# Layer 1's modulation computed on POOL during the attention of layer 0

## The diff under test

Layer 1's modulation is taken out of the experts' stage. POOL makes the products of all 16 blocks during layer 0's attention, in chains of seven operations a block (two halves of four rows), into seven accumulators. TensorE adds up each block's partitions by three matmuls with one column of ones, put between given units of the attention; their results stand in unused columns of PSUM. ScalarE copies the 48 columns out, TensorE transposes them to 48 rows in the output projection, POOL adds the bias, the rows go to DRAM, and one DMA spreads the 6144 values over all partitions, after the first two experts' weights in the queue. The scaling of the compressed probabilities moves from POOL to VectorE. The norm gains are all loaded ahead of the experts. Some semaphores are merged.

```diff
+def ada_sum_units():
+    return [2 * (b + 1) for b in range(5)] + [14, 20, 26, 30, 34, 40, 44, 48, 54, 58, 62]
+ADA_STEPS, ADA_ACCS = 7, 7
+SUM_COL = 448
...
+        next_acc = [ada_acc[:, i, :] for i in range(2)] + [mods[:, i * ADA_W:(i + 1) * ADA_W] for i in range(5)]
+        mod_cols = ada_acc[:, 0, 0:ADA_COLUMNS]
+        mod_rows, mod_bias = ada_acc[0:ADA_COLUMNS, 0, P:2 * P], ada_acc[0:ADA_COLUMNS, 0, 2 * P:3 * P]
...
+            def next_loads(first, end):
+                for b in range(first, end):
+                    for half in range(2):
+                        if b:
+                            sp.wait_ge(sem("next_chain"), ADA_STEPS * (b - 1) + (ADA_STEPS if half else 3))
+                        rows = slice(half * KD // 2, (half + 1) * KD // 2)
+                        sp.dma_start(ada_buf[:, rows, :], ada_rows[1, :, rows, b * ADA_W:(b + 1) * ADA_W])\
+                          .then_inc(sem(f"next_loaded_{half}"), 16)
...
                 if l == 0:
 
                     sp.wait_ge(sem("ffn_gate"), 1)
+                    sp.wait_ge(sem("mods_stored"), 16)
+                    sp.dma_start(mods[:, :], mods_dram.to_broadcast([P, ADA_COLS])).then_inc(sem("mods_1"), 16)
                 with sp.Fori(1, EXPERTS // 2) as i:
-                    if l == 0:
-                        ada_load(1, ada_buf[:, :, :], i - 1, "next", i - 1)
                     for u in range(2):
                         expert_load(l, i * 2 + u, u, i * 2 + (u - 1), i * 2 + (u - 1))
-                if l == 0:
-                    ada_load(1, ada_buf[:, :, :], ADA_BLOCKS - 1, "next", ADA_BLOCKS - 1)
...
             sp.wait_ge(sem("ada_read_a"), ADA_BLOCKS // 2 + GRANT)
-            sp.dma_start(gain_tile[1], norm_ffn_gain[0:1, :].to_broadcast([P, D])).then_inc(sem("norm_gain"), 16)
-
+            next_loads(0, 1)
             sp.wait_ge(sem("proj0_ready"), 4 * NT)
             for a in range(2):
                 sp.dma_start(w1[:, a, :, :], nsa_cmp_w1[0, a].rearrange("(m p) n -> p m n", p=P)).then_inc(sem("w1"), 16)
+            next_loads(1, 3)
             sp.wait_ge(sem("cmp_pe"), HIDDEN)
             sp.dma_start(w_out[0], nsa_w_out[0].rearrange("(k p) n -> p k n", p=P)).then_inc(sem("w_out_loaded"), 16)
+            next_loads(3, ADA_BLOCKS)
+            sp.wait_ge(sem("next_chain"), ADA_STEPS * ADA_BLOCKS)
...
+            sp.wait_ge(sem("mod_cols"), 1)
+            sp.dma_start(mod_bias, ada_b[1:2, :].rearrange("o (c n) -> (o c) n", n=P)).then_inc(sem("mod_bias"), 16)
+            sp.wait_ge(sem("mod_rows"), 2)
+            sp.dma_start(mods_dram.rearrange("o (c n) -> (o c) n", n=P), mod_rows).then_inc(sem("mods_stored"), 16)
             moe_loads(0)
...
+            def next_products():
+                pool.wait_ge(sem("ada_mods"), ADA_BLOCKS + GRANT)
...
+                for b in range(ADA_BLOCKS):
+                    acc = next_acc[b % ADA_ACCS]
+                    if b >= ADA_ACCS:
+                        pool.wait_ge(sem("next_summed"), b - ADA_ACCS + 1)
+                    for half in range(2):
+                        k = half * KD // 2
+                        rows = ada_buf[:, k:k + 4, :]
+                        factor = cond[:, KD + k:KD + k + 4].rearrange("p (k o) -> p k o", o=1).to_broadcast([P, 4, ADA_W])
+                        pool.wait_ge(sem(f"next_loaded_{half}"), 16 * b + 16)
+                        link(pool.tensor_tensor(rows, rows, factor, ALU.mult))
+                        link(pool.tensor_tensor(rows[:, 0:2, :], rows[:, 0:2, :], rows[:, 2:4, :], ALU.add))
+                        if half == 0:
+                            link(pool.tensor_tensor(acc, rows[:, 0, :], rows[:, 1, :], ALU.add))
+                        else:
+                            link(pool.tensor_tensor(acc, acc, rows[:, 0, :], ALU.add))
+                            link(pool.tensor_tensor(acc, acc, rows[:, 1, :], ALU.add))
...
-            for t in range(NT):
-                pool.wait_ge(sem("pc_factor"), t + 1)
-                heads = pc[:, t, :].rearrange("p (h c) -> p h c", c=NC)
-                pool.tensor_tensor(heads, heads, cmp_r(t).rearrange("p (h o) -> p h o", o=1).to_broadcast([P, HEADS, NC]), ALU.mult)\
-                    .then_inc(sem("pc_ready"), 1)
+            next_products()
+
+            pool.wait_ge(sem("mod_rows"), 1)
+            pool.wait_ge(sem("mod_bias"), 16)
+            pool.tensor_tensor(mod_rows, mod_rows, mod_bias, ALU.add).then_inc(sem("mod_rows"), 1)
             norm_shift(1)
...
+            def next_sum(b):
+                n = ADA_UNIT[b]
+                pe.wait_ge(sem("next_chain"), ADA_STEPS * (b + 1))
+                for i in range(COLS_PER_BLOCK):
+                    col = SUM_COL + COLS_PER_BLOCK * b + i
+                    ins = pe.matmul(ps[:, 6 + (n // 2) % 2, col:col + 1], next_acc[b % ADA_ACCS][:, i * P:(i + 1) * P], ones[:, 0:1],
+                                    start=False, stop=True, skip_group_check=True)
+                ins.then_inc(sem("next_summed"), 1)
...
                 if n >= 4:
                     weighted_values(n - 4)
+                    for b in range(ADA_BLOCKS):
+                        if ADA_UNIT[b] == n - 4:
+                            next_sum(b)
             pe.wait_ge(sem("oT_ready"), NT * PAIRS)
-            out_project(0)
+            out_project(0, next_rows)
...
-                dve.scalar_tensor_tensor(out=r, in0=r, scalar=cs[:, C_ROWOK + t:C_ROWOK + t + 1],
-                                         in1=gates[:, t * 48:t * 48 + HEADS], op0=ALU.mult, op1=ALU.mult).then_inc(sem("pc_factor"), 1)
+                link(dve.scalar_tensor_tensor(out=r, in0=r, scalar=cs[:, C_ROWOK + t:C_ROWOK + t + 1],
+                                              in1=gates[:, t * 48:t * 48 + HEADS], op0=ALU.mult, op1=ALU.mult))
+                dve.tensor_tensor(heads, heads, over_slots(r), ALU.mult).then_inc(sem("pc_ready"), 1)
...
-                        if l == 0 and u == 0:
-                            ada_block("next", ada_buf, 0, i, i + ADA_BLOCKS, i + ADA_BLOCKS)
```

More of the change, by code:

```diff
@@ L60 @@
 assert ADA_FIRST * ADA_W >= SC_M + D and ADA_FIRST % 2 == 0
+ADA_COLUMNS = ADA_COLS // P
+COLS_PER_BLOCK = ADA_W // P
+def ada_sum_units():
+    return [2 * (b + 1) for b in range(5)] + [14, 20, 26, 30, 34, 40, 44, 48, 54, 58, 62]
+ADA_UNIT = ada_sum_units()
+ADA_STEPS, ADA_ACCS = 7, 7
+SUM_COL = 448
 GRANT = 1
@@ L157, in build_trunk @@
         hf_dram = [nc.dram_tensor(f"hf_{l}", (SEQ, D), F32).ap() for l in range(LAYERS)]
+        mods_dram = nc.dram_tensor("mods_1", (1, ADA_COLS), F32).ap()
         z_dram = [nc.dram_tensor(f"z_{l}", (2 * SEQ, D), F32).ap() for l in range(LAYERS)]
@@ L191, in build_trunk @@
         hTk = hT[:, :].rearrange("p (k s) -> p k s", k=KD)
-        gain_tile = [hT[:, 0:D]] + 3 * [ada_buf[:, :, :].rearrange("p k n -> p (k n)")[:, 0:D]]
+        gain_tile = [hT[:, 0:D]] + [ada_buf[:, :, :].rearrange("p k n -> p (k n)")[:, i * D:(i + 1) * D] for i in range(3)]
+        next_acc = [ada_acc[:, i, :] for i in range(2)] + [mods[:, i * ADA_W:(i + 1) * ADA_W] for i in range(5)]
+        mod_cols = ada_acc[:, 0, 0:ADA_COLUMNS]
+        mod_rows, mod_bias = ada_acc[0:ADA_COLUMNS, 0, P:2 * P], ada_acc[0:ADA_COLUMNS, 0, 2 * P:3 * P]
         ssq, rstd, eps = small[:, 0:4], small[:, 4:8], small[:, 104:105]
@@ L317, in expert_load @@
                     sp.wait_ge(sem(f"gu_{l}"), before)
-                sp.dma_start(parts[0], gate_rows[:, row, :, :]).then_inc(sem(f"wg_{l}_{u}"), 16)
-                sp.dma_start(parts[1], up_rows[:, row, :, :]).then_inc(sem(f"wu_{l}_{u}"), 16)
+                sp.dma_start(parts[0], gate_rows[:, row, :, :]).then_inc(sem(f"wgu_{l}_{u}"), 16)
+                sp.dma_start(parts[1], up_rows[:, row, :, :]).then_inc(sem(f"wgu_{l}_{u}"), 16)
                 if y_before is not None:
@@ L322, in expert_load @@
                 sp.dma_start(parts[2], down_rows[:, row, :, :]).then_inc(sem(f"wd_{l}_{u}"), 16)
+            def next_loads(first, end):
[6 more added lines that the diff above has]
+                          .then_inc(sem(f"next_loaded_{half}"), 16)
             def moe_loads(l):
-                sp.wait_ge(sem("w_out_used"), NT * (l + 1))
+                sp.wait_ge(sem("y_taken"), 2 * NT * (l + 1))
                 sp.dma_start(arena[:, R_W:R_B].rearrange("p (k e) -> p k e", k=KD),
@@ L340, in moe_loads @@
                     sp.wait_ge(sem("ffn_gate"), 1)
+                    sp.wait_ge(sem("mods_stored"), 16)
+                    sp.dma_start(mods[:, :], mods_dram.to_broadcast([P, ADA_COLS])).then_inc(sem("mods_1"), 16)
                 with sp.Fori(1, EXPERTS // 2) as i:
-                    if l == 0:
-                        ada_load(1, ada_buf[:, :, :], i - 1, "next", i - 1)
                     for u in range(2):
                         expert_load(l, i * 2 + u, u, i * 2 + (u - 1), i * 2 + (u - 1))
-                if l == 0:
```

(85 more changed lines are left out.)

## The program it belongs to

```python
cond = jax.nn.silu(c)
for i in range(DEPTH):
    mod = cond @ ada_w[i] + ada_b[i]
    sh_m, sc_m, g_m, sh_f, sc_f, g_f = jnp.split(mod[:, None, :], 6, axis=-1)
    hm = rms_norm(x, norm_mix_gain[i]) * (1.0 + sc_m) + sh_m
    y = nsa_mixer(hm, ...) if i % 2 == 0 else mlstm_mixer(hm, ...)
    x = x + g_m * y
    hf = rms_norm(x, norm_ffn_gain[i]) * (1.0 + sc_f) + sh_f
    x = x + g_f * moe_ffn(hf, router_w, router_b, moe_w_gate[i], moe_w_up[i], moe_w_down[i])
```

## Where the time went without the edit

| | |
|---|---|
| time, median of 3 | 2161.26 us |
| the profiled execution | 2151.02 us, span 2148.9 us |
| TensorE busy (share of span) | 1649.9 us (77%) |
| VectorE | 633.1 us (29%) |
| ScalarE | 350.7 us (16%) |
| POOL | 226.3 us (11%) |
| DMA, bytes moved | 542.65 MB, mean 253 GB/s |

### One profiled run, no edit

The page is one execution under the profiler, slowest core; times in us unless marked ns, Lnnn a source line. Parts: engine busy times, 40 slices in busy tenths (PEclk is TensorE's granted clock), DMA queues, the critical chain, the costliest instruction groups (busy, mean ns, idle before and its releaser), DMA issues.

```text
span 2148.9 us, 18745 instructions
## 1 busy us (share of the span) xinstructions
PE 1649.9 (77%) x6611; PEld 817.2 (38%) x6611; DVE 633.1 (29%) x1295; ACT 350.7 (16%) x862; POOL 226.3 (11%) x301
## 2 busy tenths in 40 slices
PE   1898799998577776778674399998857877877872
PEld 0444677765223232323231145445523332333330
DVE  5775686632322222121211300013240010010102
ACT  1222465531000000000000111122100000000000
POOL 1100000001111111111100100010111111111100
PEclk9998699997699888889887689999769999998996
DMA  9632200002699999999996620020359999999985
GB/s 336 218 127 79 79 1 1 1 1 107 262 390 403 415 398 407 395 416 398 413 400 245 241 97 0 10 78 0 133 238 400 419 405 407 411 399 406 405 327 233
DMA packets 124067, 542.65 MB, mean 253 GB/s; under 512 B 20250, under 2 KB 57403, under 8 KB 72564
## 3 DMA queue, kind: packets, MB, share of 16 engines
q1 hardware_dynamic: 113300, 525.21, 61.5%
q0 software_dynamic: 10720, 16.82, 2.1%
HBM read 536.46 MB, written 23.86 MB: 261 GB/s over the span
## 4 chain that ended last, share of the span: by engine, by line
PE 55%; DMA 30%; DVE 6%; SPq 4%; issue 2%; ACT 1%; POOL 1%; POOLq 0%; DVEq 0%; ACTq 0%
DMA area<-in_moe_w_up 24%; PE ps L759 15%; PE ps L780 6%; PE ps L845 5%; PE ps L717 5%; PE ps L590 4%; PE ps L673 4%; PE ps L704 4%; PE ps L828 3%; DMA ada_bias<-in_ada_b 2%; PE ps L686 2%; SPq L318 1%; SPq L301 1%; DVE ada_acc L1283 1%; PE ps L578 1%
## 5 line engine op out<-in xcount | busy, mean ns | idle before, releaser
L759 PE MATMUL ps<-area,hT 128*64 128x512 f32 x2144 | 555.2, 677 | 171.8 <-DMA area<-in_moe_w_up 169.8
L759 PEld LDWEIGHTS ps<-area,hT 128*64 128x64 f32 x2144 | 188.9, 156 | 494.8 <-issue 487.3
L1606 DVE TENSOR_TENSOR hT<-hT,ps 128x256 f32<-128x256 f32 x67 | 28.2, 421 | 840.4 <-ACT hT L1130 840.4
L780 PE MATMUL ps<-area,hT 128*64 128x512 f32 x1072 | 245.7, 598 | 2.1 <-issue 1.6
L780 PEld LDWEIGHTS ps<-area,hT 128*64 128x64 f32 x1072 | 87.7, 138 | 145.6 <-issue 145.6
L1130 ACT ACTIVATE hT<-ps 128x256 f32<-128x256 f32 x67 | 25.7, 383 | 687.2 <-PE ps L759 687.2
L547 PE MATMUL ps<-ada_acc,ones 128*128 128x384 f32 x64 | 39.9, 717 | 109.1 <-DVE ada_acc L1283 109.1
L845 PE MATMUL ps<-area,hT 128*128 128x512 f32 x256 | 112.1, 600 | 0.0
L717 PE MATMUL ps<-area,hT 128*128 128x512 f32 x256 | 110.4, 593 | 1.2 <-ACT hT L1217 0.8
L484 POOL COPY row_cur<-slot_row 128x1 int32 (+1 forms) x67 | 13.0, 194 | 884.3 <-DVE hn L1615 884.3
L1283 DVE SCALAR_TENSOR_TENSOR ada_acc<-ada_buf,cond,ada_acc 128x384 f32<-128x384 f32 x168 | 104.0, 619 | 5.9
(11 more groups left out here) (261 smaller groups left out, 1608.6 us busy)
## 6 DMA issues: line engine op xcount, KB each, us to landing
area<-in_moe_w_gate SPq DMA_DIRECT2D x67, 2048.0 KB, 14.8
area<-in_moe_w_up SPq DMA_DIRECT2D x67, 2048.0 KB, 18.6
area<-in_moe_w_down SPq DMA_DIRECT2D x67, 2048.0 KB, 10.3
ada_buf<-in_ada_w SPq DMA_DIRECT2D x24, 1536.0 KB
arena<-in_ada_w SPq DMA_DIRECT2D x8, 1536.0 KB
area<-in_mlstm_w_in SPq DMA_DIRECT2D x3, 4096.0 KB, 14.8
area<-in_nsa_w_in SPq DMA_DIRECT2D x8, 920.0 KB, 14.4
area<-in_nsa_cmp_w SPq DMA_DIRECT2D x2, 2048.0 KB, 11.2
```

Source lines behind the costliest of these rows:

```text
L759: ins = pe.matmul(ps[64 * h:64 * h + 64, 0, :].rearrange("p (m n) -> p m n", m=2), xbT[u if x is None else x][:, k % 4, k // 4, :], w_gu(u ...
L780: ins = pe.matmul(ps[64 * half:64 * half + 64, 4, :], hidT[:, k % 2, k // 2, :], w_dn(u)[:, k, half * 512:(half + 1) * 512], start=(k == 0 ...
```

## On the chip

New time over old: 1.0188, so slower.

The changed kernel takes 2202.99 us (median of 4 runs, 2197.33 to 2204.63), the kernel before in the same comparison 2162.3 us: a ratio of 1.0188, 95% interval 1.0162 to 1.0214. So it is slower, by 1.9%; whether by more than 2% the interval leaves open. The profiled execution has a span of 2200.3 us, 51.4 us more than before.

What follows compares the result with a forecast made beforehand. DMA at 402 to 409 GB/s was taken to bound layer 0's experts, and TensorE was 99% busy in the attention. The terms -69 + 8 + 10 - 2 = -53 us gave 2108 us, between 2085 and 2138.

Steps and rivals of the forecast that it cites:

- POOL is idle there too: In layer 0's attention, POOL was taken as free for the products: 14 us a block, 220 us for 16 blocks.
- so no column sum should wait: POOL's products would end near 410 us and the attention at 469, so TensorE's column sums would not wait.
- That TensorE, 99% busy, sets the pace of the attention: In layer 0's attention, TensorE was taken as 99% busy, while DMA and POOL were idle.
- The rival: Early attention: POOL and VectorE slow each other by half, a block takes 21 us, time 2178 us; chance of slower 0.07.
- When POOL's stream runs: POOL's products would start near 170 us, lose some 15 behind the compression weights, and end near 410; attention ends at 469.
- The experts of layer 0, -69 us: Layer 0's experts, DMA-bound, would lose the 69 us by which they exceeded layer 1's: 568.9 against 499.8 us.
- the 17 us: End of layer 0's experts: last down waits for last bias row, eight VectorE sums and a column sum; within the 69 us.
- The broadcast load of the modulation rows, +8 us: Loading 3.1 MB of modulation rows would be paid back at 405 GB/s: 8 us.
- The 48 column matmuls, +10 us: In the attention, TensorE's 48 one-column matmuls, bound by weight loads, would add 48 x 0.2 = 10 us.
- The scaling of the compressed probabilities on VectorE instead of POOL, -2 us: At 234 to 245 us, moving this scaling to VectorE would save some 2 us of hops.
- Store, bias and transpose hidden under the output projection: Storing, adding the bias and the transpose would hide under the output projection, with no term in the sum.

## Looking back

### Why the prediction was wrong

It gave 2108 us, between 2085 and 2138, with a chance of 0.90 for faster. The time is 2202.99 us against 2162.3: slower by 1.9%. The failed step is that work put on the idle POOL beside a busy attention costs nothing but its end time ("POOL is idle there too", "so no column sum should wait"): the sum had no term for what POOL's instructions do to VectorE's. They cost 98 us.

- **The main cause.** POOL's products, 112 instructions of 1 to 2.75 us, keep VectorE out for whole instructions at a time. With the products left out and the loads and column sums kept, the attention started 31.2 us earlier and was 66.9 us shorter: they cost 98 us. The 128x128 TENSOR_SCALAR that scales the probabilities took 1384 ns on the mean instead of 344, the two-element one before the exponential 586 instead of 169. Two of the one kind (128 to 512 elements a partition, by the tile) and one of the other stand in each of the attention's 64 units (one tile of tokens, one head), and the exponential and the transposes wait on them: ScalarE's waits for the two-element one rose from 24 to 104 us. POOL's instructions alone, added to the kernel before, made its attention 121.7 us longer. Cut into four pieces each, with POOL busy longer, they cost 27 us in all, 11.8 of which TensorE spent waiting for late products, and the kernel took 2126.87 us, 1.2% less than before.
- **That TensorE, 99% busy, sets the pace of the attention.** Right for the kernel before the change and with the products left out (100 us busy of 100). It gave no margin, though: VectorE stood at 79.68 us of 100, and up to three waits of up to 2.75 us each, in a unit that took 1.7 us at the start of the attention, were past it. With POOL at work VectorE was busy 53.09 of 57 us from 283 to 340 us and 57.09 of 60 from there to 400: it set the pace. What had to be read was which VectorE instructions there go from SBUF to SBUF, not its busy share.
- **The rival.** The forecast's own strongest way to the other side named POOL and VectorE slowing each other by half, with the last column sum 55 us late and 15 us more for VectorE's own steps, for 2178 us. The place was right and the form was not: POOL hardly slowed (a block took its 12.6 us through most of the attention and 14 were forecast), nor did late column sums make the loss (TensorE waited under 1 us for POOL's products); VectorE bore it, by a factor of 4.0 on the scaling of the first tile, 2.4 on that of the second (410 to 969 ns) and 3.5 on the two-element instruction. It was worth more than the 0.07 that "slower" got.
- **When POOL's stream runs.** The forecast had it from 170 to 410 us, with 15 us lost behind the compression weights, and the attention's end at 469. It ran from 143.5 to 441 us: after its first block POOL stood idle for 53.3 us until the second block's weights came, behind the compression weights, and 30.3 us more later on, where it may have to wait until TensorE has summed an accumulator. So more of the stream fell into the attention. In the kernel before, TensorE had gone on to the output projection at 457.8 us, not at 469.
- **The experts of layer 0, -69 us.** The forecast took layer 1's experts, which have no modulation weights beside theirs, as what layer 0's would become. 568.9 to 499.7 us, -69.2: right. DMA at 407 GB/s still paces them. Of the 17 us that it put down to the last down matmul's wait for a bias row, TensorE was idle for 3.9 right ahead of the column sum; for most of the rest it ran the gate and up matmuls of that expert and another's down. The sum did not use the 17.
- **The broadcast load of the modulation rows, +8 us.** It cost nothing. It was issued at 653.93 us, behind the first two experts' weights, and moved while DMA would have idled before the first gate matmul (85% busy from 670 to 680 us, and 14% in the same place of layer 1 before, 1575 to 1585 us). Layer 0's experts now take what layer 1's took before, 499.7 and 499.8 us.
- **The 48 column matmuls, +10 us.** 9.7 us, from the attention with them (221.0 us) and without (211.3 us), both without products. The number is right, but by luck. It was 48 times 0.2 us, from 16 records of the router's matmuls in 3.25 us; those 16 records are 8 matmuls, two records each, as the 48 matmuls are 96 records here, and they were taken at a granted clock of 0.50. The two slips about cancel: in the attention with POOL's work in pieces, at a clock of 0.85, six such records took 0.83 us, and 0.2 us each would have been 1.2.
- **The scaling of the compressed probabilities on VectorE instead of POOL, -2 us.** About -0.2: with the products left out the time from the compressed scores' matmuls to the attention's first scores was 23.4 us (228.24 to 251.66), and 23.6 before (223.99 to 247.59). The attention began 4.1 us later than before in that run, not earlier. Of this, 3.4 us were there when the compression matmuls started (200.62 instead of 197.18 us): the first projection ended some 2 us later, and the compression weights, which now stand behind a block of modulation weights in the queue, were waited for 1.3 us longer. What else makes the 4.1 was not tried.
- **Store, bias and transpose hidden under the output projection.** Right: from its start to the first expert 115.1 us, and 115.7 before.
- **No term after the experts.** +8.2 us, which the forecast lacked, in the changed kernel and also with POOL's work in pieces (+7.6), so not from POOL. Most of it, 6.7 us, is the start of the first overflow block, which takes tokens that an expert's own block has no room for. Its gather began 3.8 us after the last down matmul before, probably as the late bias load had held that matmul back while the stores drained (not tried); now it begins 10.5 us after it, behind a store of 7.2 us, as in layer 1. The chain of waits at that place, before and then after:

```profile
1137.55 4.83 PE ps L780 x16
...
1146.19 7.23 DMA hn<-hf,slot_cur
```

```profile
1182.19 3.45 PE ps L849 x16
...
1187.40 7.22 DMA z<-hn,row_cur
1196.11 6.39 DMA hn<-hf,slot_cur
```

The sum with the measured terms: -69.2 for the experts, +9.7 and +1.1 in the attention, +4.1 ahead of it, -0.6 behind it, +8.2 at the end make -46.7 us, near the forecast's -53; the products' 98.1 us turn that into +51.4, which is the difference of the two profiled spans.

### What to carry to other kernels

Before work goes to an idle POOL, list what VectorE runs beside it. A TENSOR_SCALAR from SBUF to SBUF, or an instruction with both inputs in SBUF, waited here for a whole POOL instruction, however short it was itself (344 to 1384 ns, 236 to 1583 ns); a TENSOR_TENSOR with one input in PSUM, a reduction or a reciprocal did not (431 to 427, 686 to 686, 158 to 156 ns). A busy share below 100% is no margin against that, since the short instruction sits in a chain that other engines wait on. If the work has to be there, make POOL's instructions short: four pieces instead of one turned +1.9% into -1.2% here, though POOL was busy longer. Look then whether its later end makes others wait: TensorE waited 11.8 us for it.

### What the hardware showed that was not expected

- A TENSOR_SCALAR on two elements a partition is shut out like a long one: 169 ns before, 586 ns on the mean beside POOL, 877 ns with POOL's stream alone in the kernel before; the reciprocal of two elements next to it stayed at 155 to 158 ns.
- Of the instructions that are shut out, VectorE got about one in per POOL instruction: two of 0.34 us took 4.66 us beside POOL instructions of 2.75 and 1.80 us. With POOL's stream alone in the kernel before, the 128x128 scaling took 1890 ns instead of 344.
- POOL took 2.75 us for the product of 1536 elements a partition with a broadcast factor (1.8 ns an element), and 1.80 us for the sum of 768 with two full inputs (2.3 ns); whether the broadcast or the operation makes the difference was not tried. It lost little to VectorE: the 2.75 us, the median of all 32, became 3.61 and 3.87 beside VectorE's long two-input instructions at 150 and 217 us, ahead of the attention.
- VectorE's two-input instructions ahead of the attention lost too: the 128x1280 TENSOR_TENSOR went from 1492 to 1844 ns, and the SCALAR_TENSOR_TENSOR on 16 elements a partition from 236 to 1583 ns.
- TensorE's granted clock, a mean over each stretch, fell to 0.57 from 260 to 360 us, close to its lower level of 0.5, while TensorE was busy for 60.73 us of 100 and waited in each unit. It stood at 1.00 from 441 to 500 us, when POOL had ended and TensorE was busy 58.5 us of 59.
